# A hybrid decoder block on eight cores: order of the recurrence's work, unread matmuls removed, and the experts' row lists formed by matmuls

## The diff under test

In the recurrence the unread products and the banks that some of them took early are gone. The projection of `r` is issued one round later, its uses with it; `rk` is formed one round later. The product behind `Bt` is regrouped from (KK*aa)*E3 to KK*(E3*aa), so that its first half no longer waits for KK. All four mask products of a unit's scores come in two rounds in place of three, the sum of each level moves from before to behind the round's `z` work on DVE, and the offsets of the group norm pieces change. The conversion of constants moves behind the first norm loop. The DRAM list of token numbers with its zeroing, scatter and read-back goes. In its place DVE splits each place in a list into block and row, POOL builds one-hot tables by row (plain, times token number), DVE builds a one-hot table by block, and 126 matmuls accumulate the lists in PSUM. The buffers of the first three expert weights move out of the tables' way.

```diff
-POST = {"yc": (0, 0), "sq": (6, 9), "gv": (7, 10), "gr": (8, 11), "y1": (10, 18), "y3": (11, 22), "pg": (18, 22), "yo": (19, 23)}
+POST = {"yc": (0, 0), "sq": (7, 8), "gv": (10, 16), "gr": (11, 17), "y1": (12, 18), "y3": (13, 22), "pg": (18, 22), "yo": (19, 23)}
...
+        m = Mem(nc, "oh", lo, lo + 32768)
+        self.RO = [m.new(f"RO{n}", 128, BF16) for n in range(64)]
+        self.RT = [m.new(f"RT{n}", 128, BF16) for n in range(64)]
+        m = Mem(nc, "bo", lo + 3 * 12288, lo + 4 * 12288)
+        self.BO = m.new("BO", 64 * 96, BF16)
         m = Mem(nc, "e", lo, hi)
-        self.W = [m.new(f"W{i}", 6144, BF16) for i in range(LANES)]
+        late = [m.new(f"W{i}", 6144, BF16) for i in range(3, LANES)]
+        self.W = [m.new(f"W{i}", 6144, BF16) for i in range(3)] + late
...
                 self.norm_keep(v, b, i - 1, self.R_all)
-            if i == 10:
-                self.dve_consts(v)
+        self.dve_consts(v)
...
-                if o in (-12, -10, -8):
-                    k = {-12: 1, -10: 0, -8: 2}[o]
+                if o in (-12, -9, -8):
+                    k = {-12: 1, -9: 0, -8: 2}[o]
...
+                if o == -7:
+                    e.wait_ge(*at("e3", *u))
+                    if j > 0:
+                        e.wait_ge(*at("Bt", b, j - 1))
+                    e.tensor_tensor(out=self.bv[:], in0=self.E3[:], in1=self.aa[:], op=ALU.mult).then_inc(*inc("rwkv_pool", ("bv",) + u))
                 if o == -5:
                     e.wait_ge(*at("kk", *u))
-                    if j > 0:
-                        e.wait_ge(*at("Bt", b, j - 1))
-                    e.tensor_tensor(out=self.bv[:], in0=self.KK[:], in1=self.aa[:], op=ALU.mult).then_inc(*inc("rwkv_pool", ("bv",) + u))
                     e.wait_ge(*at("bv", *u))
-                    e.wait_ge(*at("e3", *u))
                     if j > 0:
                         e.wait_ge(*at("nn", b, j - 1))
-                    e.tensor_tensor(out=self.Bt[:], in0=self.bv[:], in1=self.E3[:], op=ALU.mult).then_inc(*inc("rwkv_pool", ("Bt",) + u))
+                    e.tensor_tensor(out=self.Bt[:], in0=self.KK[:], in1=self.bv[:], op=ALU.mult).then_inc(*inc("rwkv_pool", ("Bt",) + u))
...
-        def busy(bank):
-
-            e.matmul(out=bank[:, :], lhsT=self.gup[:, 0:128], rhs=hTv[:, 0, 0:512], start=True, stop=True)
...
                     first = self.take(e, R, (("Q", k) if k < 4 else ("P", k) if k < 5 else ("PT", k)) + u)
-                    busy(first)
                     e.wait_ge(*at("Pc", k - 1, *u))
...
-            ahead = None
-            if chain is not None and front is not None and front[1] in (-7, -5, -3):
-                ahead = self.take(e, R, ({-7: ("bo",), -5: ("tk_",), -3: ("tb",)}[front[1]]) + (b, front[0]))
-                busy(ahead)
...
-                if o in (-11, -9):
-                    k = {-11: 0, -9: 2}[o]
+                if o in (-10, -9):
+                    k = {-10: 0, -9: 2}[o]
...
                     v.scalar_tensor_tensor(out=self.tk[:], in0=self.tk[:], scalar=1.0, in1=self.zk[:], op0=ALU.add, op1=ALU.mult).then_inc(*done(("k2",) + u))
+                if o == -8:
                     v.wait_ge(*at("k2", *u))
+                    v.wait_ge(*at("z", 0, *u))
                     if j > 0:
                         v.wait_ge(*at("bo", b, j - 1))
                     v.scalar_tensor_tensor(out=self.rk[:], in0=self.zr[:], scalar=rw[:, 16 + hp:17 + hp], in1=self.tk[:], op0=ALU.mult, op1=ALU.mult).then_inc(*done(("rk",) + u))
...
-                if o in (-3, -2, -1):
+                if o in (-3, -2):
                     name, dst, step = ("sk", self.AQ, "AQ") if o == -3 else ("sb", self.NQ, "NQ")
-                    for half in ((0, 1), (0,), (1,))[o + 3]:
+                    for half in (0, 1):
                         v.wait_ge(*at(name, half, *u))
                         v.tensor_tensor(out=dst[j % 5][:, half * 512:(half + 1) * 512], in0=R.bank((name, half) + u)[:, :], in1=self.mask_ai[:], op=ALU.mult).then_inc(
                             *done((step, half) + u, ("free", "m", (name, half) + u)))
...
-            if level is not None and level[1] % 2 == 0 and level[1] > 0:
-                i, k = level[0], level[1] // 2
-                u = (b, i)
-                dst = self.TT[k % 2] if k < 5 else self.TTf[i % 5]
-                v.wait_ge(*at("PT", k, *u))
-                v.wait_ge(*at("T", k - 1, *u))
-                v.tensor_tensor(out=dst[:], in0=R.bank(("PT", k) + u)[:, :], in1=self.TT[(k - 1) % 2][:], op=ALU.add).then_inc(*done(("T", k) + u, ("free", "m", ("PT", k) + u)))
...
+            if level is not None and level[1] % 2 == 0 and level[1] > 0:
+                i, k = level[0], level[1] // 2
+                u = (b, i)
+                dst = self.TT[k % 2] if k < 5 else self.TTf[i % 5]
+                v.wait_ge(*at("PT", k, *u))
+                v.wait_ge(*at("T", k - 1, *u))
+                v.tensor_tensor(out=dst[:], in0=R.bank(("PT", k) + u)[:, :], in1=self.TT[(k - 1) % 2][:], op=ALU.add).then_inc(*done(("T", k) + u, ("free", "m", ("PT", k) + u)))
...
-        v.tensor_copy(out=self.SRf[:, 8 * G:8 * G + 8].rearrange("p (t k) -> p t k", k=2), in_=srt)
-        v.tensor_copy(out=self.SR[:, 8 * G:8 * G + 8].rearrange("p (t k) -> p t k", k=2), in_=srt).then_inc(*inc("out_dve", ("SR", G)))
+        n8 = slice(8 * G, 8 * G + 8)
+        v.tensor_copy(out=self.SRf[:, n8].rearrange("p (t k) -> p t k", k=2), in_=srt)
+        v.tensor_scalar(out=self.row[:, n8].rearrange("p (t k) -> p t k", k=2), in0=srt, scalar1=1.0 / 128.0, scalar2=-63.5 / 128.0, op0=ALU.mult, op1=ALU.add).then_inc(*inc("out_dve", ("bq", G)))
+        v.wait_ge(*at("bq", G))
+        v.tensor_scalar(out=self.blk[:, n8], in0=self.row[:, n8], scalar1=MAGIC, scalar2=-MAGIC, op0=ALU.add, op1=ALU.add).then_inc(*inc("out_dve", ("blk", G)))
+        v.wait_ge(*at("blk", G))
+        v.scalar_tensor_tensor(out=self.row[:, n8], in0=self.blk[:, n8], scalar=-128.0, in1=self.SRf[:, n8], op0=ALU.mult, op1=ALU.add).then_inc(*inc("out_dve", ("row", G)))
...
+    def place_rows(self, e, G):
+        e.wait_ge(*self.T.at("row", G))
+        p1 = self.c["own"][:, 3:4]
+        for n in range(8 * G, 8 * G + 8):
+            if n >= 2:
+                e.tensor_scalar(out=self.RT[n][:], in0=self.c["iota"][:], scalar1=self.row[:, n:n + 1], scalar2=128.0 * (n // 2), op0=ALU.is_equal, op1=ALU.mult)
+            ins = e.tensor_scalar(out=self.RO[n][:], in0=self.c["iota"][:], scalar1=self.row[:, n:n + 1], scalar2=p1, op0=ALU.is_equal, op1=ALU.mult)
+        ins.then_inc(*self.T.inc("out_pool", ("RO", G)))
+
     def pool_out(self, e, b):
-        if b == 0:
-            e.wait_ge(*self.T.at("tok0"))
-        for q in range(4):
-            G = b * 4 + q
-            e.wait_ge(*self.T.at("SR", G))
-            for n in range(8 * G, 8 * G + 8):
-                e.indirect_dma_start(out=self.tokd[:, :], out_offset=bass.IndirectOffsetOnAxis(ap=self.SR[:, n:n + 1], axis=0),
-                                     in_=self.TID[:, n // 2:n // 2 + 1], in_offset=None).then_inc(*self.T.dma("tok_scatter", ("tok", n)))
-            if b + 1 < NB and q == 0:
-                for k in range(2):
-                    ci = 12 + k
-                    e.dma_start(out=self.wl[k][:].rearrange("p (c n) -> p c n", c=8), in_=self.win[:, :, ci * 128:ci * 128 + 128]).then_inc(*self.T.dma(f"w_lora{k}", ("wl", b + 1, ci)))
-                for hp in range(2):
-                    self.rkv_weights(e, b + 1, hp)
+        if b + 1 < NB:
+            e.wait_ge(*self.T.at("row", b * 4))
+            for k in range(2):
+                ci = 12 + k
+                e.dma_start(out=self.wl[k][:].rearrange("p (c n) -> p c n", c=8), in_=self.win[:, :, ci * 128:ci * 128 + 128]).then_inc(*self.T.dma(f"w_lora{k}", ("wl", b + 1, ci)))
+            for hp in range(2):
+                self.rkv_weights(e, b + 1, hp)
+        else:
+            for G in range(8):
+                self.place_rows(e, G)
...
-        e.wait_ge(*at("tok", 63))
-        e.wait_ge(*at("TR"))
-        e.indirect_dma_start(out=self.TB[:], out_offset=None, in_=self.tokd.rearrange("(r t) o -> r (t o)", t=128),
-                             in_offset=bass.IndirectOffsetOnAxis(ap=self.TR[:, 0:1], axis=0)).then_inc(*dma("tok_rows", ("TB",)))
+
...
-        pt = self.take(e, self.R_xt, ("TBt",))
-        e.wait_ge(*at("TBf"))
-        e.transpose(out=pt[:, 0:128], in_=self.TBf[:], identity=self.c["ident"][:]).then_inc(*inc("exp_pe", ("TBt",)))
+        pt = self.take(e, self.R_xt, ("xil",))
+        for n in range(64):
+            if n % 8 == 0:
+                e.wait_ge(*at("RO", n // 8))
+            if n % 16 == 0:
+                e.wait_ge(*at("BO", n // 16))
+            BO = self.BO[:, n * 96:n * 96 + 96]
+            if n >= 2:
+                e.matmul(out=pt[:, 0:96], lhsT=self.RT[n][:], rhs=BO, start=False, stop=False)
```

(64 more changed lines are left out.)

3 lines of the change are left out of this document (removed).

## What the kernel has to compute

```python
h = rmsnorm(x, mix_norm_g)
cols = h @ w_in                              # 1792 recurrent, 672 attention, 2048 gate columns
# recurrence over the 2048 tokens, 8 heads of 64, state is 64 x 64 for each head
def step(state, inp):
    r_t, w_t, k_t, v_t, kk_t, a_t = inp
    sa = jnp.einsum('bhvk,bhk->bhv', state, -kk_t)
    state = (state * w_t[:, :, None, :]
             + sa[..., None] * (kk_t * a_t)[:, :, None, :]
             + v_t[..., None] * k_t[:, :, None, :])
    return state, jnp.einsum('bhvk,bhk->bhv', state, r_t)
...
y = ((y - mean) * lax.rsqrt(var + GN_EPS)) * gn_w + gn_b + bonus      # group norm of each head
merged = gate_rw * (y_rw @ w_branch_rw) + gate_mla * (attention @ w_branch_mla)
x = x + merged @ w_out
h2 = rmsnorm(x, ffn_norm_g)
# 32 experts in 4 groups: the best group, in it the best 2 of 8 experts for each token
...
x = x + sum over the token's 2 experts of gate * ((silu(h2 @ gt[e]) * (h2 @ up[e])) @ w_down[e])
out = rmsnorm(x, final_norm_g)
```

## The kernel as it stood

| what | value |
|---|---|
| times of three runs | 3208.5, 3055.8, 3190.3 us (median 3190.3) |
| the profiled execution's own time / its span | 3051.4 us / 3049.9 us |
| spans of the eight cores | 2990.9 to 3049.9 us, granted clock 0.879 to 0.887 |
| busy: PE, DVE, ACT, POOL | 2264.0 (74%), 1609.9 (53%), 1598.5 (52%), 792.1 us (26%) |
| POOL multiply-add of 128x512 f32 with two constants (L678) | mean 724 ns |
| POOL product r_bv, 128x512 f32 (L692) / r_Bt (L697) | mean 1702 / 1356 ns |
| scatter of token numbers (L1855) | 64 issues, mean 1006 ns each on POOL |

### Its profile

How to read it: one execution, slowest core, us unless ns; L and a number is a source line. 1 busy time by engine, 2 the same in 40 slices (tenths; PEclk the granted TensorE clock), 3 DMA queues, 4 the chain that set the end, 5 groups by cost and what they waited for, 6 DMA issues and landing times. The chain is left out here.

```text
span 3049.9 us, 71157 instructions; the slowest of 8 cores (2990.9 to 3049.9 us)
## 1 busy us (share of the span) xinstructions
PE 2264.0 (74%) x23389; PEld 1195.6 (39%) x23389; DVE 1609.9 (53%) x2800; ACT 1598.5 (52%) x2992; POOL 792.1 (26%) x1059
## 2 busy tenths in 40 slices
PE   4778787688889986577788868888998528888700
PEld 2444444334334453344444433333445314444300
DVE  5667777544424354666577755333434413434378
ACT  4666565358873342366466636887333224444433
POOL 2334333110001011233343311000101244445253
PEclk9799999699999997789799969999999759999955
DMA  7525233121015269433422312000527997656599
GB/s 169 71 58 86 44 65 61 23 23 11 5 70 71 21 166 167 46 64 65 64 52 57 61 23 27 8 5 31 70 22 173 83 244 232 237 201 210 213 300 314
DMA packets 177357, 298.36 MB, mean 98 GB/s; under 512 B 114018, under 2 KB 122178, under 8 KB 170992
## 3 DMA queue, kind: packets, MB, share of 16 engines
q0 software_dynamic: 130576, 172.06, 28.9%
q1 hardware_dynamic: 46432, 121.76, 16.0%
HBM read 409.85 MB, written 117.74 MB: 173 GB/s over the span
## 5 line engine op out<-in xcount | busy, mean ns | idle before, releaser
L1475 ACT ACTIVATE m_PT<-ps 128x512 bf16<-128x512 f32 (+3 forms) x640 | 290.9, 539 | 51.2 <-PE ps L1455 28.9
L1464 PE MATMUL ps<-m_PT,m_V 128*128 128x512 bf16 (+3 forms) x640 | 225.6, 355 | 70.5 <-ACT m_PT L1475 54.8
L1555 PE MATMUL ps<-p_hT,gw_wg 128*128 128x512 bf16 x1024 | 234.8, 383 | 7.4 <-DVEq L463 7.4
L1453 PE MATMUL ps<-m_QT,m_KT 128*128 128x512 bf16 (+3 forms) x640 | 221.3, 353 | 0.1
L744 PE MATMUL ps<-p_hT,rk_wrkv 128*128 128x512 bf16 x768 | 204.4, 414 | 19.7 <-DVE r_NQ L1162 12.9
L1945 PE MATMUL ps<-e_W,e_XT 128*128 128x512 bf16 x760 | 189.1, 394 | 27.7 <-DMA e_W<-wbf,e_WI 18.7
L1596 DVE SCALAR_TENSOR_TENSOR g_t<-g_t,ps 128x512 f32<-128x512 f32 x128 | 88.0, 688 | 200.6 <-PE ps L1560 189.4
L1583 ACT ACTIVATE g_t<-ps 128x512 f32<-128x512 f32 x128 | 76.4, 597 | 216.0 <-PE ps L1555 215.9
L2080 DVE CAST e_Y<-ps 128x512 bf16<-128x512 f32 x95 | 65.7, 692 | 186.9 <-PE ps L1968 123.9
L1515 POOL DMA_DIRECT2D gw_wg<-w_in x16 | 14.3, 892 | 564.0 <-PE ps L1565 394.5
L1855 POOL DMA_INDIRECT tokd<-c_TID,c_SR x64 | 64.4, 1006 | 369.1 <-DVE c_W L1799 354.0
(11 more groups left out here) (346 smaller groups left out, 5915.4 us busy)
## 6 DMA issues: line engine op xcount, KB each, us to landing
wbf<-w_all POOLq DMA_DIRECT2D x32, 1536.0 KB, 11.1
ysd<-e_Y SPq DMA_DIRECT2D x95, 256.0 KB
n_x<-x SPq DMA_DIRECT2D x32, 512.0 KB, 9.3
g_x<-x SPq DMA_DIRECT2D x32, 512.0 KB
x1s<-o_acc SPq DMA_DIRECT2D x32, 512.0 KB, 13.3
e_XA<-x1s SPq DMA_DIRECT2D x32, 512.0 KB
out<-f_OT SPq DMA_DIRECT2D x32, 512.0 KB
gw_wg<-w_in POOLq DMA_DIRECT2D x32, 256.0 KB, 5.0
```

The costliest lines, as they stand in the source:

```text
L1453: ins = e.matmul(out=pt[:, c0:512], lhsT=self.KTm[h % 2][:, kb * 128:(kb + 1) * 128], rhs=self.QT[h % 2][:, qt * 512 + c0:(qt + 1) * 512], ...
L1464: e.matmul(out=po[:, c0:512], lhsT=V[:, kb, h // 2, h % 2 * 64:h % 2 * 64 + 128], rhs=self.PT[n % NPT][:, c0:512], start=kb == 0, stop=kb ...
L1475: e.activation(out=self.PT[n % NPT][:, c0:512], in_=self.R_s.bank(("s", b, n))[:, c0:512], func=AF.Exp, scale=ATT_SCALE).then_inc(*inc("at ...
L1555: ins = e.matmul(out=pt[:, :], lhsT=w[:, c, :], rhs=hTv[:, c, sl], start=c == 0, stop=c == 7)
```

## On the chip

New time over old: 0.9427, so faster.

| | before | after |
|---|---|---|
| median of all timed executions | 3123.05 us | 2947.9 us |
| lowest | 3047.69 us | 2858.93 us |
| profiled execution, own time | 3051.4 us | 2877.2 us |
| spans of the eight cores | 2990.9 to 3049.9 us | 2832.7 to 2875.3 us |

The ratio of the times is 0.9427, with a 95% interval of 0.9285 to 0.9569: faster by about 5.7%.

What follows compares the result with a forecast made beforehand. Bound: the recurrence by fixed order on each engine, no engine full; the expert entry by POOL's wait for scattered numbers. 30 + 10 + 16 + 5 = 61 us off 3051 gave 2990 us, range 2925 to 3130.

Steps and rivals of the forecast that it cites:

- the unread products: Recurrence: removing eight unread products for each of 32 units, a third counted as on the path, saves 3%, 30 us.
- the new order of the recurrence: Recurrence: one POOL operation fewer on the way to Bt, fewer early waits for later projection and masks; 10 us.
- the experts' entry: Expert stage entry: weights start at once, token indices near 2461 in place of 2472.9; 12 to 20 us, taken as 16.
- the norm: Norm stage: DVE waited 9.03 us for constants; moving them behind the loop returns perhaps 5 us.
- The rival: Recurrence: without unread products clock falls 0.89 to near 0.75, some 60 us growth, 3090 us; slower by over 2%: 0.15.
- the step that failed: Scatter: charged only with POOL's 23.82 us wait at the expert stage's entry; the output stages got no term.

## Review

### Why the prediction was right, and what it missed

The forecast was faster, 2990 us with a range of 2925 to 3130. The median measured is 2947.9 us and the ratio 0.9427 (0.9285 to 0.9569), so the side was right and the median lies in the range. That it does is in part luck. The forecast added four terms, 30 us for the unread products, 10 for the new order of the recurrence, 16 for the experts' entry and 5 for the norm, and took their 61 us from the profiled execution of the kernel before. The profiled execution itself fell by 174 us, from 3051.4 to 2877.2, which is below the range; the median is that of four times, two of them near 3018 us and two of 2877.2 and 2858.9. The mechanism was right for the entry and the norm, and missed most of the gain. The rival was slower by a lower clock, 3090 us, and did not come.

**The output stages: the step that failed.** The forecast charged the scatter of 4-byte token numbers only for the wait at the experts' entry, and gave the output stages nothing. They gave 59 us, 187.7 to 152.9 and 142.6 to 118.4. For the first one the cause is shown: with the scatter alone put back there, read by nobody, that stage took 185.0 us, its 7920 packets of SyncE's queue took 71.2% of the stage on core 1 in place of 47.6%, and the median store of the residual stream 11.3 us in place of 6.6. With the same 32 issues as 4-byte gathers it took 153.1 us. So it was the writes to DRAM, neither GpSimd's issues nor the count of small elements; whether wider writes would do the same was not tried. In the second one the scatter was not put back, and the trace of the kernel before speaks for the same cause: its 4096-byte packets took 0.16 to 0.20 us until the first scatter was issued and, in means of 5 us stretches, 0.26 to 2.6 us behind it. The signs could be read in the kernel before: 64 issues that move next to nothing, a DMA share of 0.90 and 0.83 in these stages where PE was busy for 67 and 72%, and stores of 512 KB with a median of 13.6 us in the first of them. The Trainium skill, DMA: Bandwidth & Descriptors, Specifications, puts the smallest transfer at line rate at 512 B and says that SDMA does a read-modify-write below it; the measured asymmetry of writes and reads agrees with that, but no run here shows the read-modify-write itself.

**The unread products: a size off by a factor of two.** The forecast counted 28 us of them in 304 us of the recurrence, taking some eleven of the 83 matmuls on that line as read. None was: the line is the unread products' own and is gone after the change. They took 32.7 us there and 47.6 us of the 531.5 us of the first recurrence (core 1). A third of their time was taken to be on the path, 30 us. Removed from the kernel before they gave a ratio of 0.9974 (0.993 to 1.0018), no clear difference, and 11 us of the two recurrences (15 on cores 0 to 3); put back into the changed kernel they cost 14.6 us. In the first recurrence of core 1 they then took 48.6 us themselves, but PE was busy for only 23 us more and idle for 18 us less: the granted clock was 0.90 against 0.86 without them and the other matmuls were busy for 11 us less (mean of the cores), part of the products overlaps their neighbours in the profile, and most of the rest stood in waits. The rival had said that without them the clock would fall to near 0.75 and the recurrence grow by 60 us. Its mechanism was real, but the clock fell to 0.82 at the lowest when they alone were removed (second recurrence, core 1), and their removal still gained a little.

**The new order: sized at 10 us, 47 to 55 measured.** The recurrence fell by 82.6 us. Undone one at a time in the changed kernel, the three rounds of masks cost 21.9 us, the early sums of the inverse's levels 16.4 (both together 30.8), the early projection of `r` 17.5, the old group norm offsets nothing (-0.9). That is 47.4 us with the masks and level sums undone together, 54.9 with each by itself. Each of these figures rests on one profile, with some 5 us of noise, and the projection's share is the least sure, as 14.5 of its 17.5 us stood in one of the two stages. The unread products add 14.6, and the first weights, late beside the scatter, at most 10.6 (the second recurrence's growth with the scatter put back, where the untouched first one grew by 5.4 as well). That makes 62 to 80 of the 82.6; the regrouped product behind `Bt` was not run alone (PE's wait for `Bt` in the first recurrence of core 1 fell from 5.4 to 0.5 us). The forecast named only the wait for the state and the way to `Bt`. Others were for PSUM banks, some 25 us in the first recurrence (mean of the cores). On core 1 the projection waited 7.3 us and the next unit's first products 6.2 us in one recurrence for the mask product of the preceding unit to free a bank; with the new masks this is 0.5 us and nothing. And PE waited 11.8 us (mean of the cores) for DVE to free a bank by forming `r_zv`, the mixed projection of v, which stood behind the sum of a level of the inverse; with the sum moved behind it this is 1.1 us, with the sum alone put back 10.1.

**The experts' entry and the norm: right in size.** Forecast 16 and 5 us, measured 16.8 us to the first turned block (56.7 to 39.9, mean of the cores), 21.3 us over the stage, and 4.5 us. The token indices were forecast 23 us into the stage on core 1 and were there after 22.5. One step went otherwise: the forecast had the weights start at once, but on core 1 they started 21.6 us into the stage, though their indices were there after 7.6, behind GpSimd's last tables.

**The main cause:** the scattered writes of 4-byte token numbers to DRAM held up the other transfers of the output stages (59 us in both stages; 32.1 of the first one's 34.8 us came back with the scatter alone, the second one's was not put back), and in the recurrence it is the order of DVE's and PE's pieces (47 to 55 of 82.6 us), more than the unread work on TensorE (11 to 15).

### What to carry to other kernels

A scatter of single words to DRAM was charged here to every transfer beside it, so look at the landing times of the large stores around it and not only at who waits for its result; this list of some eight thousand numbers was cheaper formed on chip. In a fixed order of work, look for what frees the PSUM bank that a matmul takes, not only for what writes its inputs. Unread matmuls that keep the clock up should be tried with and without in the order as it now is: here putting them back cost half a per cent (14.6 us).

### What the runs showed of the hardware

4-byte writes to DRAM from 32 indirect DMAs of 128 elements lengthened the 4096-byte packets of another queue from about 0.2 us to 0.7 to 1.5 us (means of 5 us stretches) during the first eight and for some 25 us behind them, and a stage by 32 us; 4-byte reads of the same count left it at 153.1 us.

GpSimd's two table steps of 128x128 took 0.71 and 0.79 us in the median, and 3.68 and 3.48 us while DVE compared two SBUF operands over 128x1536 elements, four times in a row (core 1 after the change, at the entry of the expert stage: POOL at 2289.64 and 2293.40, DVE from 2289.40 for 6.86 us). Beside DVE's reduction of 128x2048 elements, one operand, just before (2286.56 to 2288.85), they took 0.71 and 0.79 us as ever. The Trainium skill, SBUF — State Buffer, Terms, describes a port pair that DVE and GpSimd share, locked for a whole instruction, the loser blocked; the trace agrees, 3.68 against 0.71 us. By the difference of these times, an estimate, it put off the weights' gathers behind these tables by some 6 us.

Not settled: in the tail of the second output stage before, on core 1, small DVE steps that depend only on DVE stood some 2 us apart in place of 0.1, without any wait that the profile names:

```profile
2422.95 0.44 DVE L1760 TENSOR_TENSOR n_MM<-c_EQ 128x128 bf16<-128x128 bf16 x1 [0.55 <-issue]
2425.52 0.42 DVE L1764 TENSOR_TENSOR_SCAN n_cs<-n_mt,n_MM 128x128 f32<-128x128 f32 x1 [2.13 <-issue]
2427.77 0.29 DVE L1768 TENSOR_TENSOR n_cs<-n_cs,c_MS 128x128 f32<-128x128 f32 x1 [1.82 <-issue]
```

After the change the same three steps of core 1 start at 2270.39, 2270.95 and 2271.55. From the first of them to the one behind the third it took 6.3 us on core 1 before, and 1.5 to 1.6 us on the other seven cores, on all eight after the change, and on all eight at the end of the first output stage with the scatter put back. So it is one core's delay in one execution, and the cause is open.
